# A new order of instructions behind both attentions, at the first layer's tail, and in the first layer's expert loop

## What was changed

The order of the instructions on each engine is another behind both attentions; ScalarE takes over a copy of VectorE; three experts of the first layer keep their numbers instead of two; in the first layer's expert loop the up products of step i + 1 come ahead of the down products of step i on TensorE, with the gate and the loads in a matching order; in the last layer the table of the extra ranks is made during step 0; and at the first layer's tail GpSimd adds a tile's rows ahead of the norm of the tile before. HID moves and becomes four tiles deep, and diag and one scratch row move.

```diff
-EARLY = (2, 1)
-CAPS = ((4, 4, 9, 7, 6, 6) + (5,) * 4 + (4,) * 7 + (0,) + (3,) * 13 + (2,) * 20 + (1,) * 13,
+EARLY = (3, 1)
+CAPS = ((4, 4, 4, 9, 7, 6, 6) + (5,) * 3 + (4,) * 8 + (0,) + (3,) * 13 + (2,) * 18 + (1,) * 14,
...
-        HID = u(11264, 2, 256)
+        HID = u(8192, 4, 256)
...
 # SyncE, loads
-                    if n >= SLOTS:
+                    if n < SLOTS:
+                        load_down_of(b, e, f"w2_landed{b}")
+                    elif l < DEPTH - 1:
+                        if n > SLOTS:
+                            sp.wait_ge(sem("down_done"), STEP0[l] + LAST[l][LOADS[l][n - SLOTS - 1]] + 1)
+                            load_down_of((n - 1) % SLOTS, before, f"w2_landed{(n - 1) % SLOTS}")
+                        before = e
...
 # GpSimd, tail of the first layer
-                for n, t in enumerate(tiles):
+                def add_rows(n):
                     pair = RB[n % 2][1][:, 2, :]
                     gp.wait_ge(sem(f"rb_landed{n % 2}1"), 16 * (n // 2 + 1))
                     gp.tensor_tensor(pair, pair, RB[n % 2][1][:, 3, :], ALU.add).then_inc(sem("rb_added"), 1)
                     gp.wait_ge(sem("rb_added"), 2 * n + 1)
                     gp.tensor_tensor(pair, pair, FF[:, n, :], ALU.add).then_inc(sem("rb_added"), 1)
+                add_rows(0)
+                add_rows(1)
+                for n, t in enumerate(tiles):
                     if n + 2 < len(tiles):
                         read_back(n + 2)
+                    if n and n + 1 < len(tiles):
+                        add_rows(n + 1)
                     rstd(l, "fin", t)
...
 # TensorE behind the attention, four tiles (places, turn_table, ids, permute are the old code as functions)
-                logits(0)
-                shared_up(0)
-                if nt == 4:
                     turn_h(2)
+                    logits(0)
+                    shared_up(0)
                     logits(1)
-                    shared_up(1)
                     turn_h(3)
                     logits(2)
                     logits(3)
+                    shared_up(1)
+                    places()
+                    shared_up(2)
+                    turn_table()
+                    ids()
+                    shared_up(3)
+                    permute()
+                    shared_down(0)
...
 # TensorE, last layer
                     slots(0)
-                    shared_down(1)
-                    extra_table()
-                    pe.wait_ge(sem("sff_ready"), 2 * TILES * l + 2 * nt)
                     pe.wait_ge(sem("piece_ready"), 6)
-                    pe.wait_ge(sem("xtable_ready"), l + 1)
                     for g in range(2):
                         gather_rows(0, g).then_inc(sem("xg_turned"), 1)
+                    shared_down(1)
...
 # TensorE, step loop of the first layer
                 turn_rows(0)
+                up_step(0)
+                turn_rows(1)
                 for i in range(steps):
-                    up_step(i)
-                    if i + 1 < steps:
-                        turn_rows(i + 1)
+                    pe.wait_ge(sem("hid_ready"), first + i + 1)
+                    expert_turn()
                     if i + NB < steps:
                         slots(i + NB)
-                    pe.wait_ge(sem("hid_ready"), first + i + 1)
-                    expert_turn()
+                    if i + 1 < steps:
+                        up_step(i + 1)
+                    if i + 2 < steps:
+                        turn_rows(i + 2)
                     down_step(i)
...
 # ScalarE: both halves of a turned tile are its own now
-                def ht2_low(x):
+                def turned_h(x):
                     t = tiles[x]
                     act.wait_ge(sem("h_turned"), TILES * l + x + 1)
                     do(hT[:, 0:4, t * P:(t + 1) * P], bk(0, 4, P), ACT.Copy).then_inc(sem("ht2_low"), 1)
+                    do(hT[:, 4:8, t * P:(t + 1) * P], bk(1, 4, P), ACT.Copy).then_inc(sem("ht2_high"), 1)
...
 # VectorE
-                def ht2_high(x):
-                    t = tiles[x]
-                    dve.wait_ge(sem("h_turned"), TILES * l + x + 1)
-                    V_.tensor_copy(hT[:, 4:8, t * P:(t + 1) * P], bk(1, 4, P)).then_inc(sem("ht2_high"), 1)
...
-                after_mixing(0)
-                after_mixing(1)
-                ht2_high(0)
-                if nt == 4:
-                    after_mixing(2)
-                    ht2_high(1)
-                    after_mixing(3)
-                    ht2_high(2)
+                for x in range(nt):
+                    after_mixing(x)
+                dve.wait_ge(sem("h_ready"), TILES * l + nt)
                 shared_hidden(0)
```

More of the change, by code:

```diff
@@ L358, in build @@
         key, beat = u(7808, NE), u(7872, NE)
-        diag = U[:, 7936:8032].bitcast(BF16)
+        diag = U[:, 10752:10848].bitcast(BF16)
+        spare = u(10848, NE)
         RC, ones4 = u(8032, NE), u(8096, NE)
@@ L571, in _ @@
                     load_up_of(b, e, f"w13_landed{b}")
-                    if n >= SLOTS:
+                    if n < SLOTS:
[5 more added lines that the diff above has]
+                        before = e
+                        if n == len(LOADS[l]) - 1:
+                            sp.wait_ge(sem("down_done"), STEP0[l] + LAST[l][LOADS[l][n - SLOTS]] + 1)
+                            load_down_of(b, e, f"w2_landed{b}")
+                    else:
                         sp.wait_ge(sem("down_done"), STEP0[l] + LAST[l][LOADS[l][n - SLOTS]] + 1)
-                    load_down_of(b, e, f"w2_landed{b}")
+                        load_down_of(b, e, f"w2_landed{b}")
                 sp.wait_ge(sem("down_done"), STEP0[l] + LAST[l][LOADS[l][len(LOADS[l]) - SLOTS]] + 1)
@@ L1118, in hidden_turn @@
                     for c in range(2):
-                        last = nc.tensor.transpose(bank[3][:, c * P:(c + 1) * P], HID[:, x % 2, c::2], ident[:, :])
+                        last = nc.tensor.transpose(bank[3][:, c * P:(c + 1) * P], HID[:, x, c::2], ident[:, :])
                     return last
@@ L1134, in shared_down, with places, turn_table, ids @@
                     last.then_inc(sem("shared_down_done"), 1)
+                def places():
+                    pe.wait_ge(sem("sel_ready"), l + 1)
+                    pe.wait_ge(sem("dve_start"), 3)
+                    pe.wait_ge(sem("pool_set"), 4)
+                    for x in range(nt):
+                        for y in range(x + 1):
+                            mm(bank[0][:, x * NE:(x + 1) * NE], (tri if y == x else ones)[:, :], selb[:, y, :], y == 0, y == x)
+                    for y in range(nt):
+                        mm(bank[1][:, 0:NE], ones[:, :], selb[:, y, :], y == 0, y == nt - 1)
+                    for j in range(2):
+                        for y in range(nt):
+                            last = mm(bank[1][64 * j:64 * j + 64, NE:NE + 1], selb[:, y, :], ones[:, 0:1], y == 0, y == nt - 1)
+                    last.then_inc(sem("places_done"), 1)
+                def turn_table():
+                    pe.wait_ge(sem("pc_ready"), l + 1)
+                    for x in range(nt):
+                        last = nc.tensor.transpose(bank[7][:, x * P:(x + 1) * P], PC[:, x, :], ident[:, :])
+                    last.then_inc(sem("pc_turned"), 1)
+                def ids():
+                    pe.wait_ge(sem("rank_ready"), l + 1)
+                    pe.wait_ge(sem("small_landed"), 16 * len(small))
+                    mm(bank[1][0:1, 3 * NE:4 * NE], row_no[0:NE, :], R2[0:NE, 0:NE])
+                    mm(bank[1][0:NE, 2 * NE:3 * NE], ones4[0:NE, :], RC[0:NE, :])
+                    last = mm(bank[1][NE:P, 2 * NE:3 * NE], ones4[0:NE, :], RC[0:NE, :])
+                    last.then_inc(sem("ids_done"), 1)
+                def permute():
+                    pe.wait_ge(sem("pct_ready"), l + 1)
+                    for x in range(nt):
+                        last = mm(bank[0][:, x * P:(x + 1) * P], PCT[:, x * P:(x + 1) * P], R2[:, :])
+                    last.then_inc(sem("permuted"), 1)
                 project(0)
@@ L1151, in _ @@
                     logits(3)
-                else:
+                    shared_up(1)
[6 more added lines that the diff above has]
+                    shared_down(0)
+                else:
+                    logits(0)
+                    shared_up(0)
                     turn_h(1)
                     logits(1)
-                pe.wait_ge(sem("mix_added"), 2 * TILES * l + 2 * nt)
@@ L1156, in _ @@
[L1156 to L1169, removed]
-                if nt == 4:
-                    shared_down(1)
-                pe.wait_ge(sem("pc_ready"), l + 1)
-                for x in range(nt):
-                    last = nc.tensor.transpose(bank[7][:, x * P:(x + 1) * P], PC[:, x, :], ident[:, :])
@@ L1176, in _ @@
[L1176 to L1190, removed]
+                    pe.wait_ge(sem("mix_added"), 2 * TILES * l + 2 * nt)
+                    shared_down(0)
+                    places()
```

(130 more changed lines are left out.)

13 lines of the change are left out of this document (5 added, 8 removed).

## The computation

```python
x = layer_norm(ALPHA * x + g_a * mixed, ln1_w, ln1_b)          # the same for the context in the first layer
h = modulate(x, sh_f, sc_f)
scores = sigmoid(h @ router_w)                                  # (tokens, 64)
_, top_idx = top_k(scores + router_bias, 8)
top_s = take_along_axis(scores, top_idx, -1)
top_w = 2.5 * top_s / sum(top_s)
for e in range(64):                                             # w1, w3: 1024 x 256, w2: 256 x 1024
    idx, wts = tokens that chose e, their weights
    acc[idx] += ((silu(h[idx] @ w1[e]) * (h[idx] @ w3[e])) @ w2[e]) * wts
ff = acc + (silu(h @ sw1) * (h @ sw3)) @ sw2                    # the shared expert
x = layer_norm(ALPHA * x + g_f * ff, ln2_w, ln2_b)
```

## The kernel as it stood

| | before |
|---|---|
| median of 3 runs (lowest to highest) | 2236.97 us (2231.7 to 2238.45) |
| profiled execution: time, span | 2239.95 us, 2238.1 us |
| TensorE matmul busy | 1936.0 us (86%), 11825 matmuls |
| VectorE, ScalarE, GpSimd busy | 835.4, 395.2, 270.7 us |
| DMA | 565.64 MB, mean 253 GB/s |
| chain that ended last | PE 70%, DVE 11%, DMA 7%, issue 4%, ACT 3%, POOL 2% |

### Profiler output for the unedited kernel

The page is one execution under the profiler, slowest core; times in us unless marked ns, Lnnn a source line. Parts: engine busy times, 40 slices in busy tenths (PEclk is TensorE's granted clock), DMA queues, the critical chain, the costliest instruction groups (busy, mean ns, idle before and its releaser), DMA issues.

```text
span 2238.1 us, 29477 instructions
## 1 busy us (share of the span) xinstructions
PE 1936.0 (86%) x11825; PEld 1043.6 (47%) x11826; DVE 835.4 (37%) x1755; ACT 395.2 (18%) x791; POOL 270.7 (12%) x246
## 2 busy tenths in 40 slices
PE   3987978999899999999894778877869999999994
PEld 1564763568544343334331347664644344434432
DVE  2464553438422222222211636354452333333234
ACT  0322323310111111111110023323111001000000
POOL 1120220012111111111111502120120000000000
PEclk9999998999999999999997889988989999999998
DMA  8215141963489999999964812101329999998961
GB/s 296 65 51 175 57 149 57 341 243 150 187 351 410 407 398 385 412 401 377 415 276 165 327 48 75 54 31 45 151 97 371 421 420 416 388 416 337 421 277 47
DMA packets 128656, 565.64 MB, mean 253 GB/s; under 512 B 18216, under 2 KB 51768, under 8 KB 77576
## 3 DMA queue, kind: packets, MB, share of 16 engines
q1 hardware_dynamic: 104624, 497.92, 56.3%
q0 software_dynamic: 18560, 64.19, 7.4%
q10 hardware_dynamic: 5336, 1.64, 0.3%
HBM read 550.48 MB, written 26.84 MB: 258 GB/s over the span
## 4 chain that ended last, share of the span: by engine, by line
PE 70%; DVE 11%; DMA 7%; issue 4%; ACT 3%; POOL 2%; ACTq 2%; SPq 0%; DVEq 0%; POOLq 0%
PE bank L780 66%; DVE U L1667 6%; ACT U L1413 3%; DMA U<-in_moe_w 2%; ACTq L1418 2%; PE bank L1224 1%; POOL rout L611 1%; DVE U L2148 1%; DMA U<-mod_dram 1%; PE bank L1054 1%; DMA ring<-in_moe_w 1%; DMA EW<-in_moe_w 1%; DMA h_dram<-U 0%; DVE U L1820 0%; DVE stats L1676 0%
## 5 line engine op out<-in xcount | busy, mean ns | idle before, releaser
L780 PE MATMUL bank<-U 128*32 128x512 f32 (+10 forms) x5084 | 945.5, 404 | 80.4 <-ACT U L1413 31.4
L780 PEld LDWEIGHTS bank<-U 128*128 128x128 f32 (+7 forms) x5084 | 426.5, 132 | 424.0 <-issue 322.6
L1413 ACT ACTIVATE U<-bank 128x256 f32<-128x256 f32 (+6 forms) x502 | 241.7, 498 | 1427.8 <-PE bank L780 1239.7
L780 PE MATMUL bank<-ring,U 128*32 128x512 f32 (+3 forms) x1768 | 439.1, 552 | 13.1 <-ACT U L1413 8.5
L780 PE MATMUL bank<-EW,U 128*32 128x512 f32 (+2 forms) x912 | 315.4, 603 | 11.1 <-DMA ring<-in_moe_w 5.2
L780 PEld LDWEIGHTS bank<-ring,U 128*32 128x32 f32 (+2 forms) x1768 | 172.1, 136 | 157.4 <-issue 130.4
L2148 DVE SCALAR_TENSOR_TENSOR U<-bank,idxf,U 128x256 f32<-128x256 f32 x73 | 35.3, 484 | 508.2 <-ACT U L1413 508.2
L1667 DVE TENSOR_TENSOR U<-U,bank 128x512 f32<-128x512 f32 (+1 forms) x209 | 119.7, 575 | 226.7 <-PE bank L780 136.5
L780 PE MATMUL bank<-hT,U 128*32 128x512 f32 (+2 forms) x528 | 200.8, 600 | 2.6 <-DVE U L2232 2.6
L780 PE MATMUL bank<-hT,ring 128*128 128x512 f32 (+2 forms) x416 | 176.1, 582 | 5.2 <-ACT hT L1413 3.2
L1667 DVE TENSOR_TENSOR U<-U 128x512 f32<-128x512 f32 (+4 forms) x191 | 154.8, 863 | 0.8
(11 more groups left out here) (206 smaller groups left out, 1332.6 us busy)
## 6 DMA issues: line engine op xcount, KB each, us to landing
U<-in_moe_w SPq DMA_DIRECT2D x150, 1024.0 KB, 14.6
ring<-in_moe_w SPq DMA_DIRECT2D x104, 1024.0 KB, 14.0
EW<-in_moe_w SPq DMA_DIRECT2D x78, 1024.0 KB, 13.6
hT<-in_moe_w SPq DMA_DIRECT2D x52, 1024.0 KB, 14.6
ring<-in_w_mod SPq DMA_DIRECT2D x48, 1024.0 KB, 7.4
ring<-in_w_in SPq DMA_DIRECT2D x22, 1024.0 KB, 7.0
ring<-in_w_out SPq DMA_DIRECT2D x8, 1024.0 KB, 6.5
U<-y_dram POOLq DMA_DIRECT2D x4, 2048.0 KB, 9.4
```

Of the source, the lines that this page charges most:

```text
L780: return nc.tensor.matmul(o, lhsT, rhs, start=start, stop=stop)
L1413: return nc.scalar.activation(o, i, f, **kw)
```

## Forecast, written ahead of the run

The prediction took full DMA engines, hence weight loads, to bound the first layer's steps, and loads to bound the last layer's. Sum: 2237 - 35 - 10 - 9 = 2183 us, range 2150 to 2212.

## On the chip

The kernel now needs 0.6% less time.

The changed kernel takes 2223.35 us (median of 16 runs, 2215.64 to 2229.45) against 2235.59 us before (16 runs): ratio 0.994, 95% interval 0.9928 to 0.9952. It is faster by 12 us; 54 us were forecast, and the time lies above the range of 2150 to 2212 us. The profiled execution (2229.45 us, span 2227.5 us) is the longest of the 16, so single stretches of it can be some us long.

A forecast was written before the change was run, and what follows sets the result against it.

The forecast's parts named there:

- 35 us from the first layer's steps and their start: First layer's expert steps and their start together: 35 us gained, where DMA is not full.
- most of the freed time turns into waits for weights: First layer's steps: DMA engines already full, share 1.00 at 411 GB/s, so most TensorE time freed goes to weight loads.
- 44 x 2.4 = 106 us: First layer's 44 steps: TensorE idles 2.4 us in each during gate, turn and copy; up products between could return 106 us.
- 562 us of 620: From 580 to 1200 us: some 231 MB moved, taking 562 us of the 620 at 411 GB/s.
- The 14.9 us: First layer's steps: one load had to be waited for 14.9 us, given as a sign that DMA is full.
- The start of the steps sooner: Start of the first layer's steps: DMA not full there, so a gain counted with the steps in the same 35 us.
- 7 us from a third early expert: First layer, ahead of the table: the third early expert, 3 MB, brings some 7 us more of loads.
- 10 us from the tail: First layer's tail: three of four tiles' GpSimd additions, 2.3 + 3.2 us each, go under VectorE's work; 10 us gained.
- some of it again: First layer's tail: the read-back takes back part of the gain from the hidden GpSimd additions, leaving 10 us.
- 9 us from the last layer's front: Last layer: ScalarE's copy lets 48 matmuls of 12.0 us run before; 9 us kept after a later slot 4's cost.
- the 10 us forecast: Last layer: the table, and with it the weights, come some 10 us sooner with ScalarE's copy.

## Afterwards

### Why the prediction was wrong

The direction was right and the size was not: 54 us were forecast and 12 us came. The main cause is in the first layer's expert steps. The new order takes away TensorE's waits for the gate, and nearly all that it frees is then spent in waits for expert weights. With three quarters of the up weights' loads left out after the first five experts, the changed kernel ran the 44 steps in 532.1 us and the kernel before in 572.3 us, a gain of 40.2 us; with all loads they take 570.9 and 576.0 us, a gain of 5.1 us. In the waits of TensorE over the steps, 32.6 us ended by ScalarE and VectorE turned into 30.2 us ended by loads.

- **35 us from the first layer's steps and their start: this step failed.** The steps gave 5.1 us and their start lost 6.2 us. The forecast said that most of the freed time turns into waits for weights, and it priced what is left far too high. It rested on two readings. The first was 44 x 2.4 = 106 us as what could be had. The 2.4 us are the pause between two long pieces of the chain, and TensorE does other work in them: the window from 680 to 720 us had it busy for 37.49 of 40 us, which is 0.8 us of idle time per 13.15 us step, some 36 us in all; measured without load pressure, the changed steps are worth 40.2 us. The second was that the loads had room at the steps' two ends, by a division of all bytes by the rate of the full middle, 562 us of 620. A load goes out only when its slot is free, so room at the ends can't be used by the middle, where DMA already ran at a share of 1.00. From 600 to 1190 us the changed kernel moves 221.8 MB at a mean of 376 GB/s, not 411, and the kernel before 222.8 MB at 378. The 14.9 us that the forecast took for a wait for one load were its whole flight; TensorE waited 3.5 us for it.
- **The start of the steps sooner: wrong in sign.** The forecast counted a gain there within the same 35 us and named no cost. With the shared expert's down products behind the routing, the stretch from tile 2's output projection to the first up product grew from 79.0 to 85.2 us. About 2.7 us of that are idle time of TensorE: the four down products run one after another, each behind a turn and a copy of its own. About 3.4 us are longer busy time, at a mean granted clock of 0.94 instead of 0.98: 32 logits matmuls took 6.92 us at a clock of 0.50, behind a wait of 1.16 us for VectorE, and 3.68 us at 1.00 before. With the old order put back in the first layer alone, the stretch was 79.0 us again and the kernel took 2214.6 us.
- **7 us from a third early expert, within the same 35 us: not borne out.** Its load left ahead of the ranks, at 543.6 us, but DMA then stood almost still from 560 to 589 us (1 GB/s), and the next loads left at 589.2 and 612.4 us, because their slots were held by the shared expert's products. So DMA stood idle with that load already done, and nothing shows that the steps ran sooner for it. It was not run by itself.
- **10 us from the tail: wrong in sign.** Three additions of GpSimd were to go under VectorE's work. Those for tiles 1 and 3 do, but the read-back of tile 2 now stands behind the additions for tile 1 and goes out 10 us later, and the chain that ended last holds its flight of 11.9 us and behind it tile 2's own additions, 2.35 and 3.21 us. With the old tail put back the stretch fell from 88.7 to 83.8 us and the kernel took 2217.1 us. That the read-back takes "some of it again" was named and priced too low.
- **9 us from the last layer's front: this held.** With ScalarE's copy alone added to the kernel before, the kernel took 2226.2 us, 10 us less (7 to 15 us by its interval), and the stretch from the output projection to the end was 13.5 us shorter. The table came 13.3 us sooner (57.3 us behind the projection's start instead of 70.6 us), against the 10 us forecast. TensorE waits for loads in five places in the steps behind it, and none of the 13.3 us was lost there. With the whole change that stretch is 16.7 us shorter in the profiled execution and some 20 us in four other traces that have it; which of the last layer's other moves brings the rest was not tried.

The last layer thus carries the measured gain, mostly by that copy, and the first layer's parts nearly cancel: 5.1 us won in the steps, 6.2 and 2.9 us lost around them. The total of 12 us comes from a term that held and from losses that were forecast as gains.

One thing stays open. With the old step loop put back, the changed kernel took 2233.6 us and its steps 583.3 us, 7.3 us more than the same loop before the change. TensorE waited 9.0 us for loads in them, against 3.5 us before. A later free slot is not the cause: slot 4's load leaves 2.3 us ahead of the first up product with the old loop put back and 2.4 us ahead of it before the change. The ranks' new split into steps, which came with the third early expert, is left; it wasn't tried alone, and what it costs the changed kernel isn't known.

On the transfer rate, the Trainium skill's page "DMA: Bandwidth & Descriptors", section "Measured (HBM→SBUF, 128 partitions, SWDGE, issued from GpSimd)", gives 425 GB/s for a 16 MB load, with the other core of the pair idle. The trace comes near it, with weight loads of 1 MB each that SyncE issues: from 680 to 720 us, at a DMA share of 1.00 and 1.01, all transfers together move 411 GB/s before the change and 420 GB/s after it.

### What to carry to other kernels

A gap on the chain is not idle time: take the idle time of the engine from its busy time in a window of that stage. Then look at what is at its limit in the same window. Where DMA's share is 1.00 in the middle of a loop, a faster order of matmuls there brings little of what it frees (here 5 of 40 us), while what lets a load-bound loop start sooner can keep all of its microseconds (here 13 of 13). Work that has waits of its own is best left where other work stands beside it; moved to the end of a stretch, it shows them. The issue of a transfer that is moved behind an addition delays everything behind that transfer (here by 10 us). And one profile of each kernel isn't enough for a gain of a few microseconds: the same code took 36.6 and 41.3 us in one stretch.

### What the runs showed of the hardware

Some waits for weights cost more than their own length. TensorE waited 3.12 us for a load before 758.70 us. Windows of the changed kernel around it:

```profile
740.00:750.00 10.00, 10.00 (x34) 4.74 (x33) 2.28 (x7) 0.87 (x2) 2.02 (x2) 1.00 1.01 419
...
758.00:762.00 4.00, 3.30 (x16) 0.92 (x20) 0.00 (x0) 0.00 (x0) 0.93 (x1) 0.50 1.00 418
762.00:768.00 6.00, 6.00 (x48) 1.77 (x44) 0.00 (x0) 0.00 (x0) 0.00 (x0) 0.79 1.03 425
```

The granted clock fell from 1.00 (2.4 GHz) to 0.50 (1.2 GHz) behind the wait and came back in the window after it, and the up products there took 9.96 us where others of that size took 7.1 to 7.4 us. The same came behind a wait of 5.04 us (9.69 us, the first 5.3 us of them at a clock of 0.50), but not behind one of 2.42 us (7.07 us at a clock of 1.00), and in the kernel before not behind its one wait of 3.50 us for a load (7.10 us at 1.00), so the length of the wait doesn't tell it alone. Over 616 to 1090 us the granted clock is 0.96 after the change and 1.00 before, where TensorE's waits for the gate were many and none over 1.5 us. That is part of why 30.2 us of waits could eat 38.8 us.

VectorE's additions slow down beside GpSimd's. Changed kernel, VectorE in the tail, with GpSimd adding from 1251.46 us and idle at 1265.85 us:

```profile
1251.59 3.30 DVE L1728 TENSOR_TENSOR U<-U 128x1024 f32<-128x1024 f32 x1
...
1265.85 1.23 DVE L1728 TENSOR_TENSOR U<-U 128x1024 f32<-128x1024 f32 x1
```

The same instruction takes 3.30 us or 1.23 us. GpSimd's first addition runs from 1251.46 to 1253.81 us, and VectorE's instruction ends 1.1 us behind it, about its own length when alone. Three of VectorE's instructions in the tail were drawn out to about 3.3 us before the change and five took 2.9 to 3.3 us after it, another part of the tail's missing gain. The Trainium skill's page "SBUF — State Buffer", section "Who interferes with whom", states that a VectorE instruction with two SBUF inputs contends with a GpSimd instruction that reads SBUF, for a shared pair of ports that one of them holds at a time. These rows agree with it.
